# Input projection of a hybrid recurrent decoder: the gate unit first, the convolution history stored by GpSimd, another order of stores

### What is the reference?

```python
D_MODEL = 1024; SEQ = 2048; DEC_BATCH = 8; DEC_SEQ = 8; CONV_W = 4
def mixer(h, w_in, b_in, f_bias, conv_w, A_log, dt_bias, lb, out_norm, w_out, st):
    z = (h @ w_in + b_in).astype(F32)
    mq, mk, mv, mo, mi, mf, gqkv, gg, gb, ga, hq, hf, hi, hg = split_cols(z)
    ...
    xc = jnp.concatenate([buf0.astype(F32), gqkv], axis=1)
    conv = jax.nn.silu(sum(cw[j] * xc[:, j:j + L] for j in range(CONV_W)))
    buf1 = xc[:, L:]                       # the last 3 rows: p_conv, s_conv
    gq, gk, gv = jnp.split(conv, 3, axis=-1)
    gq = l2norm(heads(gq, G_HEADS)) * HEAD_DIM ** -0.5
    gk = l2norm(heads(gk, G_HEADS))
    ...
    lf = jnp.logaddexp(jnp.log(lb), jnp.log1p(-lb) + jax.nn.log_sigmoid(hf))
    ...
```

### What was edited?

The gate unit becomes the first of each group instead of the ninth, and (11, 12) takes the tenth place instead of the last. The last rows of the convolution input are no longer copied by VectorE and stored by SyncE at the end of the stage: in the last group GpSimd stores them for each conv chunk straight from `z`, two small DMAs a chunk, 18 in all. The GpSimd loop goes through each chunk r once, row stores of unit m - 1 first, then those of m - 2, then the normed ones of m - 4, where before it went the other way round. The squares, head sums and logarithms of the norm move one product earlier. At the start of the stage, constants and the sums of the first weights come ahead of the first splits.

```diff
--- before.py
+++ after.py
@@ -401,8 +401,8 @@
                                    ).then_inc(scaled, 1)
 
 
-IN_PAIRS = [(22, 23), (1, 2), (3, 4), (24, 25), (5, 6), (7, 8), (26, 27), (9, 10), (0, 0), (28, 29), (14, 15), (30, 13),
-            (16, 17), (31, 32), (18, 19), (20, 21), (11, 12)]
+IN_PAIRS = [(0, 0), (22, 23), (1, 2), (3, 4), (24, 25), (5, 6), (7, 8), (26, 27), (9, 10), (11, 12), (28, 29), (14, 15),
+            (30, 13), (16, 17), (31, 32), (18, 19), (20, 21)]
 IN_UNITS = len(IN_PAIRS)
 CHUNK_RAW, CHUNK_GATED = range(*C_RAW), range(*C_OUTGATE)
 CHUNK_NORMED, CHUNK_VALUE, CHUNK_FORGET = range(*C_CONVN), range(*C_CONVV), range(*C_FORGET)
@@ -437,9 +437,9 @@
             [S(f"{n}{r}") for r in range(2)] for n in ("row", "ra_out", "conv", "silu", "sig", "square", "done", "kept",
                                                        "tmp", "soft", "rnormed"))
         (whi_ready, wlo_ready, xhi_ready, xlo_ready, prod, sums, diffs, p1_ready, p16_ready, p167_ready, p165_ready,
-         c11_ready, c12_ready, c21_ready, c22_ready, norm, log, hist_in, conv_out, cst, lb_exp, lb_left, lb_step, tap) = (
+         c11_ready, c12_ready, c21_ready, c22_ready, norm, log, hist_in, cst, lb_exp, lb_left, lb_step, tap) = (
             S(n) for n in ("whi", "wlo", "xhi", "xlo", "prod", "sums", "diffs", "p1", "p16", "p167", "p165", "c11", "c12",
-                           "c21", "c22", "norm", "log", "hist_in", "conv_out", "cst", "lb_exp", "lb_left", "lb_step", "tap"))
+                           "c21", "c22", "norm", "log", "hist_in", "cst", "lb_exp", "lb_left", "lb_step", "tap"))
         CSTS = 6
 
         group = lambda n: n // IN_UNITS
@@ -455,7 +455,7 @@
         s_stored = lambda n: 32 * sum(1 for m in range(n % 2, n + 1, 2) if is_fresh(m))
         cell = lambda a, i: a[:, i].rearrange("p (k c) -> p k c", k=KH)
 
-        chunk_of = lambda n, r: None if not 0 <= n < UNITS or (r and IN_PAIRS[rank(n)] == (C_GATE, C_GATE)) else IN_PAIRS[rank(n)][r]
+        chunk_of = lambda n, r: None if not 0 <= n < UNITS or (rank(n) == 0 and r) else IN_PAIRS[rank(n)][r]
         is_in = lambda n, r, chunks: chunk_of(n, r) is not None and chunk_of(n, r) in chunks
         before = lambda n, r, chunks: sum(1 for m in range(n) if is_in(m, r, chunks))
         user = lambda n, r: before(n, r, USERS)
@@ -467,6 +467,8 @@
 
             if is_in(n, r, [C_GATE]):
                 return 16
+            if is_in(n, r, CHUNK_CONV):
+                return 32 if group(n) == TGROUPS - 1 else 0
             return 32 if is_in(n, r, CHUNK_RAW) or is_in(n, r, CHUNK_FORGET) else 0
 
         left_z = lambda n, r: sum(leaves_z(m, r) for m in range(n % 2, n + 1, 2))
@@ -519,11 +521,6 @@
                         load_w(n + 2, i)
                     if n and loads_block(n - 1) and i in (1, 3, 5, 6):
                         load_x(group(n - 1) + 1, (1, 3, 5, 6).index(i))
-            for r in range(2):
-                sp.wait_ge(conv[r], before(UNITS, r, CHUNK_CONV))
-            sp.dma_start(d["p_conv"].rearrange("j p k -> p j k"), carry[:]).then_inc(conv_out, 16)
-            sp.dma_start(d["s_conv"].rearrange("j p b k -> p j b k"), hist[:]).then_inc(conv_out, 16)
-            sp.wait_ge(conv_out, 32)
             for u in range(2):
                 sp.wait_ge(s_out[u], s_stored(UNITS - 2 + (UNITS + u) % 2))
 
@@ -547,24 +544,6 @@
 
             for m in range(1, UNITS + 5):
                 for r in range(2):
-                    n = m - 4
-                    if is_in(n, r, CHUNK_NORMED):
-                        pool.wait_ge(done[r], user(n, r) + 1)
-                        store(n, r, chunk_of(n, r) - 1, ra[:, r], ra_out[r])
-                for r in range(2):
-                    n = m - 2
-                    if is_in(n, r, CHUNK_VALUE) or is_in(n, r, CHUNK_GATED):
-                        pool.wait_ge(done[r], user(n, r) + 1)
-                        store(n, r, chunk_of(n, r) - 1, ra[:, r], ra_out[r])
-                    elif is_in(n, r, CHUNK_FORGET):
-                        pool.wait_ge(kept[r], before(n, r, CHUNK_FORGET) + 1)
-                        store(n, r, R_HG0 + 2 * r + 1, ra[:, r], ra_out[r])
-                for r in range(2):
-                    n = m - 2
-                    if is_in(n, r, CHUNK_FORGET):
-                        pool.wait_ge(done[r], user(n, r) + 1)
-                        store(n, r, R_HG0 + 2 * r, zr(n, r), z_out[n % 2][r])
-                for r in range(2):
                     n = m - 1
                     if is_in(n, r, [C_GATE]):
                         pool.wait_ge(row[r], n + 1)
@@ -573,6 +552,25 @@
                     elif is_in(n, r, CHUNK_RAW):
                         pool.wait_ge(row[r], n + 1)
                         store(n, r, chunk_of(n, r) - 1, zr(n, r), z_out[n % 2][r])
+                    elif is_in(n, r, CHUNK_CONV) and group(n) == TGROUPS - 1:
+                        j = chunk_of(n, r) - C_CONVN[0]
+                        pool.wait_ge(row[r], n + 1)
+                        pool.dma_start(d["p_conv"][j], z[:, n % 2, r, L(n):L(n) + Z0]).then_inc(z_out[n % 2][r], 16)
+                        pool.dma_start(d["s_conv"][j], seqs(zr(n, r)[:, L(n):GRP_T])[:, :, NT - Z0:NT]).then_inc(z_out[n % 2][r], 16)
+                    n = m - 2
+                    if is_in(n, r, CHUNK_VALUE) or is_in(n, r, CHUNK_GATED):
+                        pool.wait_ge(done[r], user(n, r) + 1)
+                        store(n, r, chunk_of(n, r) - 1, ra[:, r], ra_out[r])
+                    elif is_in(n, r, CHUNK_FORGET):
+                        pool.wait_ge(kept[r], before(n, r, CHUNK_FORGET) + 1)
+                        store(n, r, R_HG0 + 2 * r + 1, ra[:, r], ra_out[r])
+                    if is_in(n, r, CHUNK_FORGET):
+                        pool.wait_ge(done[r], user(n, r) + 1)
+                        store(n, r, R_HG0 + 2 * r, zr(n, r), z_out[n % 2][r])
+                    n = m - 4
+                    if is_in(n, r, CHUNK_NORMED):
+                        pool.wait_ge(done[r], user(n, r) + 1)
+                        store(n, r, chunk_of(n, r) - 1, ra[:, r], ra_out[r])
             for r in range(2):
                 pool.wait_ge(ra_out[r], 32 * user(UNITS, r))
                 for u in range(2):
@@ -603,9 +601,9 @@
                         pe.matmul(dst, wh, xl, start=False, stop=False)
                         mm = pe.matmul(dst, wl, xh, start=False, stop=(k == KH - 1))
                     mm.then_inc(prod, 1)
-                    if is_in(n - 2, 0, CHUNK_NORMED) and i in (2, 4, 6):
-                        head_sums(n - 2, *((0, 0), (0, 1), (1, 0))[i // 2 - 1])
-                    if is_in(n - 3, 0, CHUNK_NORMED) and i == 1:
+                    if is_in(n - 2, 0, CHUNK_NORMED) and i in (1, 3, 5):
+                        head_sums(n - 2, *((0, 0), (0, 1), (1, 0))[i // 2])
+                    if is_in(n - 3, 0, CHUNK_NORMED) and i == 0:
                         head_sums(n - 3, 1, 1)
 
         @block.scalar
@@ -689,27 +687,27 @@
                         forget_soft(n, r)
                 n = m - 2
                 if is_in(n, 0, CHUNK_NORMED):
-                    if 1 <= i < 3:
-                        conv_square(n, i - 1)
+                    if i < 2:
+                        conv_square(n, i)
                     if i == 2:
                         act.preload_act_table_set(LN_EXP)
-                    if i in (3, 5):
-                        norm_log(n, 0, i // 5)
+                    if i in (2, 4, 6):
+                        norm_log(n, *((0, 0), (0, 1), (1, 0))[i // 2 - 1])
                 n = m - 3
                 if is_in(n, 0, CHUNK_NORMED):
-                    if i in (0, 2):
-                        norm_log(n, 1, i // 2)
+                    if i == 1:
+                        norm_log(n, 1, 1)
                     if i == 2:
                         norm_root(n, 0)
                         norm_root(n, 1)
 
-            for i in range(PRODUCTS):
-                split_w(0, i)
-                split_x(0, i)
             act.wait_ge(cst, CSTS)
             act.activation(lb[:, 1, :], lb[:, 0, :], ACT.Exp).then_inc(lb_exp, 1)
             act.wait_ge(lb_left, 1)
             act.activation(lb[:, 3, :], lb[:, 2, :], ACT.Ln).then_inc(lb_exp, 1)
+            for i in range(PRODUCTS):
+                split_w(0, i)
+                split_x(0, i)
             for n in range(UNITS + 3):
                 for i in range(PRODUCTS):
                     if n < UNITS:
@@ -776,8 +774,6 @@
                     dve.wait_ge(hist_in, 16)
                     then(dve.tensor_copy(line[:, r, :, 0:Z0], hist[:, j]))
                     then(dve.tensor_copy(line[:, r, :, Z0:Z0 + NT], seqs(zr(n, r)[:, k:GRP_T])))
-                    dve.tensor_copy(carry[:, j], zz[:, k:k + Z0])
-                    dve.tensor_copy(hist[:, j], line[:, r, :, NT:NT + Z0])
                 for t in range(CONV):
                     wt = keep["convw"][:, t, j:j + 1]
                     if t == 0:
```

(11 more changed lines are left out.)

### Where does the old version spend its time?

How to read it: one execution, slowest core, us unless ns; L and a number is a source line. 1 busy time by engine, 2 the same in 40 slices (tenths; PEclk the granted TensorE clock), 3 DMA queues, 4 the chain that set the end, 5 groups by cost and what they waited for, 6 DMA issues and landing times. The chain is left out here.

```text
span 3420.9 us, 60870 instructions
## 1 busy us (share of the span) xinstructions
PE 3052.8 (89%) x22405; PEld 2898.2 (85%) x22405; DVE 2646.1 (77%) x4712; ACT 1755.0 (51%) x3014; POOL 867.5 (25%) x1040
## 2 busy tenths in 40 slices
PE   6789899899469999999577969999899999999996
PEld 5789899899458888888565859999899999999996
DVE  5889878878548888888555668889976788767887
ACT  4554665655325555555203446554456645566552
POOL 1011111111146666666210001111211122111121
PEclk8899999999779999999669989999999999999998
DMA  8455556545542222221305645767887688876794
GB/s 299 143 190 180 190 164 212 171 151 176 191 177 89 98 98 97 94 93 60 109 4 183 216 142 205 250 236 211 231 245 260 213 270 228 242 248 223 230 256 144
DMA packets 315329, 617.31 MB, mean 180 GB/s; under 512 B 43682, under 2 KB 137048, under 8 KB 310940
## 3 DMA queue, kind: packets, MB, share of 16 engines
q1 hardware_dynamic: 266236, 492.33, 43.4%
q0 software_dynamic: 46944, 103.33, 11.1%
q10 hardware_dynamic: 1856, 17.77, 1.3%
HBM read 415.54 MB, written 197.77 MB: 179 GB/s over the span
## 5 line engine op out<-in xcount | busy, mean ns | idle before, releaser
L3183 PE MATMUL ff_ps<-ff_x_hi,ff_w_hi 128*128 128x352 f32 x2688 | 873.6, 325 | 38.4 <-DVE ff_x_lo L3316 30.3
L3185 PE MATMUL ff_ps<-ff_x_hi,ff_w_lo 128*128 128x352 f32 x2688 | 864.6, 322 | 0.0
L3184 PE MATMUL ff_ps<-ff_x_lo,ff_w_hi 128*128 128x352 f32 x2688 | 863.7, 321 | 0.0
L3225 ACT ACTIVATE ff_w_hi<-ff_wp 128x512 fp32r<-128x512 f32 x672 | 417.2, 627 | 469.0 <-PE ff_ps L3185 430.8
L3312 DVE TENSOR_TENSOR ff_w_lo<-ff_wp,ff_w_hi 128x512 fp32r<-128x512 f32 x672 | 460.3, 688 | 109.9 <-ACT ff_w_hi L3225 106.5
L3183 PEld LDWEIGHTS ff_ps<-ff_x_hi,ff_w_hi 128*128 128x128 f32 x2688 | 505.8, 188 | 45.9 <-issue 36.5
L602 PE MATMUL pin_ps<-pin_x_hi,pin_w_hi 128*128 128x352 f32 x1428 | 483.4, 339 | 36.4 <-DVE pin_x_lo L761 20.5
L3184 PEld LDWEIGHTS ff_ps<-ff_x_lo,ff_w_hi 128*128 128x128 f32 x2688 | 507.6, 189 | 0.0
L3185 PEld LDWEIGHTS ff_ps<-ff_x_hi,ff_w_lo 128*128 128x128 f32 x2688 | 506.1, 188 | 0.0
L604 PE MATMUL pin_ps<-pin_x_hi,pin_w_lo 128*128 128x352 f32 x1428 | 467.1, 327 | 0.0
L603 PE MATMUL pin_ps<-pin_x_lo,pin_w_hi 128*128 128x352 f32 x1428 | 466.9, 327 | 0.0
(11 more groups left out here) (567 smaller groups left out, 5687.9 us busy)
## 6 DMA issues: line engine op xcount, KB each, us to landing
ff_wp<-in_w_unit SPq DMA_DIRECT2D x320, 256.0 KB, 4.2
ff_wp<-tmp_w_sums SPq DMA_DIRECT2D x256, 256.0 KB, 4.4
in_wp<-in_w_in SPq DMA_DIRECT2D x170, 256.0 KB, 3.4
in_wp<-tmp_w_sums_in SPq DMA_DIRECT2D x136, 256.0 KB, 3.4
tmp_f<-ff_st POOLq DMA_DIRECT2D x192, 176.0 KB, 3.8
xp<-tmp_f SPq DMA_DIRECT2D x48, 704.0 KB, 9.2
tmp_yo<-ff_st POOLq DMA_DIRECT2D x176, 176.0 KB, 5.7
tmp_w_sums<-ff_wp SPq DMA_DIRECT2D x32, 768.0 KB, 5.7
```

Source lines behind the costliest of these rows:

```text
L3183: pe.matmul(dst, wh, xh, start=(k == 0), stop=False)
L3184: pe.matmul(dst, wh, xl, start=False, stop=False)
L3185: mm = pe.matmul(dst, wl, xh, start=False, stop=(k == KH - 1))
L3225: act.activation(w_hi[:, i], wp[:, n % 2, W_OF[i]], ACT.Copy).then_inc(whi_ready, 1)
```

### How long did it take before?

| | |
|---|---|
| median of 3 executions | 3423.3 us (3421.73 to 3424.47) |
| the profiled execution | 3423.3 us, span 3420.9 us |
| PE, DVE, ACT, POOL busy | 89%, 77%, 51%, 25% of the span |
| first and last matmul of the input projection | 90.1 and 894.0 us |
| stage in 200 to 300 us | PE 91.08, DVE 85.49, ACT 53.43 us of 100, granted clock 0.94 |
| stage in 400 to 600 us | PE 192.76, DVE 165.53, ACT 117.32 us of 200, granted clock 0.99 |
| stage in 700 to 740 us | PE 36.32, DVE 29.75, ACT 20.72 us of 40, granted clock 0.91 |

### Faster or slower?

The kernel now needs 1.6% more time.

The changed kernel takes 3477.74 us (median of 4 executions, 3476.3 to 3481.64), against 3423.89 us before: ratio 1.0161, 95% interval 1.0143 to 1.0178, so 54 us slower. The span of the profiled execution grew from 3420.9 to 3477.7 us. The last matmul of the projection moved from 894.0 to 947.4 us, and that is nearly all of it.

The account below looks back on a forecast made before the run. The prediction took matmuls to fill most of the projection, the rest mostly PE waiting for VectorE and ScalarE. Gains of 12 us against losses of 20 and 2 us, tail nothing, gave net +10 us: 3433 us, range 3413 to 3450.

Parts of the forecast that it names:

- Stall of VectorE, 6.5 us a unit: Last group, chunks 24, 26, 28, 30: conv taps wait for the late ra store, VectorE stalls some 6.5 us each.
- Passing VectorE's stall on to PE: in full at two units, by half at the other two: Last group: PE takes the first two stalls in full, about half of the others; +20 us in sum.
- The prediction's way to the other side: Projection: the stall falls into slack as PE runs up to seven products ahead, gains stand, 3413 us; faster had chance 0.15.
- Gains of 12 us from start, unit order, copies and forget stores: Projection: constants first 2 us, conv taps moved 2 at start and each boundary, copies 2, forget rows 2; -12 us.
- the 4 us that start and order were given there: First group: 2 us from constants and weight sums before the splits, 2 us from conv taps moved off the start.
- 2 us more were forecast: Second group: a 2 us gain at a group boundary, from conv taps moved away from the splits of x.
- Head sums one product earlier, 2 us: Norm in the projection: PE waits earlier for the same squares, a loss of 2 us.
- Tail, nothing: End of the projection: gated last unit means more ScalarE and VectorE work but fewer stores queued behind it, so no change.

### Why the prediction had the direction right and the size wrong

The prediction was 3433 us, 10 us more than before, in 3413 to 3450 us; the kernel took 3477.74 us.

**The main cause.** In the last token group GpSimd now issues the store of the buffer `ra` behind the wait for the next conv unit's affine row and behind that unit's two history stores, and VectorE's convolution taps of the same unit wait for this store to land. That happens at four units and took 54.4 us in the trace, 13.6 us each, in a group that became 55.8 us longer. With the stores of `ra` put back ahead and everything else of the change kept, the kernel stood at a ratio of 1.001 (0.9997 to 1.0022) to the one before. With only the store loop and its history stores put into the kernel before, the ratio was 1.0172, and with the whole change 1.0161.

**Stall of VectorE, 6.5 us a unit: right place, wrong size. This is the step that failed.** The prediction added the issues to the median landing time of the stores before the change, 3.6 us. But these stores now are issued right behind the history stores. The median landing time of `ra` stores in the last group was 11.1 us, with 12.9 us for their sample part, and the stall was 13.6 us a unit. Without history stores but with the late place the wait was 3.0 us a unit, with the prompt history's (1.5 KB each) 7.0 us in the fastest of four executions, with both 13.6 us. So the place is worth 3.0 us and the two history stores 10.6 us, though all issues up to the awaited one take GpSimd under 4 us. How the 10.6 us divide is open: that fastest execution gives 4.0 us to the first store, but the median of its kernel was another 10.6 us longer as a whole, 2.7 us for each of the four units if it all lay there. The sample history is 12 KB, read as pieces of 3 floats, 12 bytes, from `z`: 1024 pieces a store, by its shape of 128 partitions, 8 sequences and 3 columns. That the pieces are what makes it slow is argued from this shape; no run changed them alone.

The Trainium skill, "DMA: Bandwidth & Descriptors", section "Why small descriptors are slow (HBM only)", says that small descriptors carry a fixed overhead each. The trace agrees in direction: 12 KB took a median of 11.1 us to land where 320 KB of `z` took 3.7 us. No run here shows that this overhead is what fills the 11.1 us. The same page of the Trainium skill, "Queues, rings and completion order", says where it treats the DMAs of SyncE and ScalarE that the increment of the semaphore lands only after every earlier write of that DMA engine, across its queues. The trace fits: a store of `ra` took 11 us behind a slow one, and a weight load of SyncE's queue issued during the same stall took 9.1 us instead of a median of 3.4 us. No run here separates that rule from the time that the small pieces themselves keep the DMA engines busy, or shows that it holds for GpSimd's stores.

**Passing VectorE's stall on to PE: in full at two units, by half at the other two: wrong at the second pair.** The third group grew by 55.8 us for 54.4 us of waits, so nothing was absorbed. The other traces say the same: without the history stores it grew by 11.0 us for 12.1 us of waits, without the sample history's alone by 25.9 us for 27.8 us, with the norm at its old products by 60.2 us for 62.3 us, and with only the store loop changed by 59.1 us for 59.1 us. PE did run ahead, busy 13.42 us of the first 16 us of one stall, then stood for 18.21 us. A lead of one unit moves the gap, it doesn't fill it: VectorE's work is the same and it starts 14 us late. The prediction's way to the other side, in which the stall would fall into this slack and the kernel take 3413 us, fails at the same point.

**Gains of 12 us from start, unit order, copies and forget stores: mostly not there.** The first group gained 7.5 us, more than the 4 us that start and order were given there; the second lost 5.1 us of it, where 2 us more were forecast. The runs bear both out: in the five traces with the new unit order the first split of x at the end of the first group came at 363.5 to 365.0 us, in the two with the old order at 371.9 and 375.2 us; the second group then took 256.0 to 260.3 us against 254.1 and 253.3 us. The forget unit now stands one unit later in its group, and ScalarE's wait for a forget store (9.0 us at the second boundary) ends at 622.70 us, just ahead of the first split of x at 623.58 us. That this placing took the 5.1 us was not tried. With the stall removed the last matmul started at 895.2 us against 894.0 us before, one trace each, so over the stage no gain is seen; in that run VectorE and ScalarE waited another 6.2 and 6.0 us for history stores that held `z`.

**Head sums one product earlier, 2 us: nothing measurable.** With the norm at its old products the ratio was 1.0161 again. The 40.2 us that PE waited for squares in the last group were VectorE's stall seen from PE. Together with PE's wait for VectorE to read PSUM they came to 62.0 us; with the old products the same two waits came to 64.4 us, 16.5 us at the head sums and 47.9 us at the products.

**Tail, nothing: wrong by 4 us.** From the last matmul of the projection to the first of the gates it took 40.6 us after and 36.4 us before. The last unit is now a gated one, whose last store is issued at 960.32 us, 13 us after the last matmul, where before it was 6 us. The unit order goes with it in every run: with only the store loop changed, and so the old last unit, the tail took 35.9 us, in the four other runs with the new order 40.6 to 43.3 us.

The sum from the traces: +55.8 us in the third group, +4.2 us in the tail, -2.4 us in the first two, 57.6 us of a span that grew by 56.8 us.

### What carries over to other kernels?

When one queue issues all stores, write down for each store who waits for it, and keep those that free a buffer ahead of those that nobody waits for; a store placed behind a wait inherits that wait. Price a store that others queue behind by its own time to landing, not by its issue time or its bytes, and a store behind a slow one by the slow one's landing. Where two engines already wait on each other in turn, don't count on one's lead to hide the other's stall: here PE could run a unit ahead, and stalls of VectorE of 3 to 19 us at the start of a unit's work passed on nearly whole in every trace.

### What did the runs show of the hardware that was not expected?

A store of 1.5 KB, by its shape 128 pieces of 12 bytes, took GpSimd 0.55 us to issue and 3.0 to 11.4 us to land; one of 12 KB in 1024 such pieces took 0.90 us to issue and 9.0 to 14.7 us to land. The issue times hardly tell the two apart, nor from a 320 KB store (0.87 us). The kernel before stored the whole sample history, 108 KB, in one store of SyncE from a packed copy, and that landed after 7.3 us. While the small stores were under way, a weight load from another engine's queue was slow too: 8.7 to 11.5 us at the start of the four stalls, against medians of 3.0 and 3.4 us.

After the long gap PE came back at a lower clock: the granted clock was 1.00 of the full 2.4 GHz in 718 to 734 us and 0.56 in 734 to 750 us, where PE was busy 0.37 us. When PE worked again it was 0.50, the 1.2 GHz level, in 749.6 to 752.9 us, where most matmuls of the projection took 0.49 us, and 0.99 in 752.9 to 754 us, where they took 0.32 us. The pair of head sums that ended the gap took 1.54 us, the next pair 0.83 us (timeline of PE after):

```profile
756.72 0.83 PE L586 MATMUL pin_ps<-pin_rb,headsum 128*128 128x352 f32 x2 [0.84 <-ACT pin_rb L666]
```
